# Hybrid decoder block on eight cores: the first norm's transposes done by DMA from chunk 2 on

**Profile.** How to read it: one execution, slowest core, us unless ns; L and a number is a source line. 1 busy time by engine, 2 the same in 40 slices (tenths; PEclk the granted TensorE clock), 3 DMA queues, 4 the chain that set the end, 5 groups by cost and what they waited for, 6 DMA issues and landing times.

```text
span 2931.5 us, 50681 instructions; the slowest of 8 cores (2918.7 to 2931.5 us)
## 1 busy us (share of the span) xinstructions
PE 2771.7 (95%) x15366; PEld 1323.2 (45%) x15366; DVE 1808.1 (62%) x3886; ACT 1357.1 (46%) x2234; POOL 383.9 (13%) x746
## 2 busy tenths in 40 slices
PE   3469799999999999999999999999999999999997
PEld 1234344444444444444444444444444444444443
DVE  2656757667575666757566675756667475666653
ACT  4365343544545354454535445453544545354442
POOL 0021110202002020200202020020202002020101
PEclk9779999999999999999999999999999999999999
DMA  9989855544545554454545445455544545555354
GB/s 281 322 277 312 248 168 155 166 143 141 173 140 173 155 166 144 141 173 140 173 155 166 144 141 173 140 173 155 166 144 141 173 139 175 155 166 151 116 151 140
DMA packets 188168, 502.35 MB, mean 171 GB/s; under 512 B 21568, under 2 KB 21824, under 8 KB 187904
## 3 DMA queue, kind: packets, MB, share of 16 engines
q1 hardware_dynamic: 163584, 412.33, 47.0%
q0 software_dynamic: 24320, 86.78, 8.0%
HBM read 443.45 MB, written 55.57 MB: 170 GB/s over the span
## 4 chain that ended last, share of the span: by engine, by line
PE 88%; DMA 5%; issue 2%; ACT 2%; DVE 2%; SPq 0%; POOL 0%; DVEq 0%; ACTq 0%; POOLq 0%
PE ps L641 20%; PE ps L657 20%; PE ps L677 20%; PE ps L550 15%; PE ps L623 7%; DMA sb_fT<-ada_w_l 2%; PE ps L527 2%; PE ps L583 1%; PE ps L598 1%; PE ps L560 1%; DMA sb_wdn<-wdn_bf 1%; PE ps L536 1%; ACT sb_hTm L731 1%; PE ps L606 0%; DVE sb_a1b L1027 0%
## 5 line engine op out<-in xcount | busy, mean ns | idle before, releaser
L677 PE MATMUL ps<-sb_wdn,sb_fT 128*128 128x512 bf16 x2816 | 677.8, 381 | 2.1 <-DMA sb_wdn<-wdn_bf 1.8
L641 PE MATMUL ps<-sb_hTf,sb_wsu 128*128 128x512 bf16 x2816 | 665.3, 380 | 8.2 <-DVE sb_a1b L1027 5.0
L657 PE MATMUL ps<-sb_hTf,sb_wsu 128*128 128x512 bf16 x2816 | 663.5, 379 | 0.0
L1017 DVE SCALAR_TENSOR_TENSOR sb_a1b<-ps,sb_pack,sb_a1b 128x511 f32<-128x511 f32 x352 | 263.0, 747 | 408.0 <-ACT sb_a1b L795 407.9
L550 PE MATMUL ps<-sb_hTm,sb_wsi 128*128 128x512 bf16 x2176 | 503.2, 380 | 9.5 <-ACT sb_wsi L710 4.6
L657 PEld LDWEIGHTS ps<-sb_hTf,sb_wsu 128*128 128x128 bf16 x2816 | 275.7, 98 | 332.9 <-issue 2.6
L641 PEld LDWEIGHTS ps<-sb_hTf,sb_wsu 128*128 128x128 bf16 x2816 | 271.7, 98 | 323.9 <-issue 16.9
L677 PEld LDWEIGHTS ps<-sb_wdn,sb_fT 128*128 128x128 bf16 x2816 | 258.6, 98 | 301.8 <-issue 37.0
L795 ACT ACTIVATE sb_a1b<-ps,sb_pack 128x512 f32<-128x512 f32 x352 | 270.8, 769 | 176.3 <-PE ps L641 175.3
L550 PEld LDWEIGHTS ps<-sb_hTm,sb_wsi 128*128 128x128 bf16 x2176 | 212.9, 98 | 269.7 <-issue 16.4
L692 ACT ACTIVATE sb_junk<-sb_xin 128x1024 bf16<-128x1024 f32 x192 | 202.3, 1054 | 204.6 <-DVE sb_xin L1001 162.5
(11 more groups left out here) (125 smaller groups left out, 2676.4 us busy)
## 6 DMA issues: line engine op xcount, KB each, us to landing
sb_wsu<-wup_bf SPq DMA_DIRECT2D x660, 256.0 KB, 2.9
sb_wdn<-wdn_bf SPq DMA_DIRECT2D x150, 512.0 KB, 3.7
sb_wsi<-ws_bf SPq DMA_DIRECT2D x135, 512.0 KB, 3.5
out<-sb_xin POOLq DMA_DIRECT2D x64, 512.0 KB, 4.1
sb_xin<-x POOLq DMA_DIRECT2D x52, 512.0 KB, 8.1
sb_xin<-w_up_l SPq DMA_DIRECT2D x24, 512.0 KB, 10.4
wup_bf<-sb_wsu POOLq DMA_DIRECT2D x44, 256.0 KB, 7.8
sb_xin<-w_down_l SPq DMA_DIRECT2D x22, 512.0 KB, 6.9
```

Source lines behind the costliest of these rows:

```text
L641: ins = e.matmul(ps[t % 2][:, :], lhsT=wsu[n % NWU][:, 0, kc, :], rhs=hTf[:, kc, :], start=kc == 0, stop=kc == 7)
L657: ins = e.matmul(ps[2 + j % 2][:, :], lhsT=wsu[n % NWU][:, 1, kc, :], rhs=hTf[:, kc, :], start=kc == 0, stop=kc == 7)
L677: ins = e.matmul(ps[tt][:, :], lhsT=fT[:, j, tt * 128:(tt + 1) * 128], rhs=wdn[w % NWD][:, j - DB[b][0], :], start=j == 0, stop=j == NJ - 1)
L1017: e.scalar_tensor_tensor(out=a[:, 1:T], in0=gate[:, 0:T - 1], scalar=fw[:, j, 1:2], in1=a[:, 1:T], op0=ALU.mult, op1=ALU.add).then_inc(dv_ ...
```

**Old kernel.**

- time, median of 3 runs: 2927.8 us (2927.43 to 2928.68)
- the profiled execution's own time: 2933.06 us
- its span, slowest core: 2931.5 us (cores 2918.7 to 2931.5)
- mean granted TensorE clock: 0.978 to 0.983 on the eight cores
- TensorE busy: 2771.7 us, 95%
- VectorE busy: 1808.1 us, 62%
- ScalarE busy: 1357.1 us, 46%
- TensorE in the chain that ended last: 88%
- DMA: 502.35 MB, mean 171 GB/s

**Computes.**

```python
# x (8, 8192, 1024) f32; D_IN = 2304; D_FF = 2816; window 128; 8 query and 2 key/value heads of 64
h = rms_norm(x, norm1_g) * (1.0 + sc1) + sh1          # first norm: scale and shift per channel
proj = h @ w_in + b_in                                # input projection
q, k, v, gb, gc, xs = split(proj)
y_attn = sliding_window_attention(rope(q), rope(k), v, sinks)
y_conv = gc * causal_dwconv3(gb * xs, conv_w)
x = x + g1 * (concat(rms_norm(y_attn), rms_norm(y_conv)) @ w_o)
h = rms_norm(x, norm2_g) * (1.0 + sc2) + sh2          # second norm
gate, val = split(h @ w_up)
f = silu(causal_dwconv3(gate, ffn_conv_w, ffn_conv_b)) * val
out = rms_norm(x + g2 * (f @ w_down), final_norm_g)
```

**Patch.** From chunk 2 on, TensorE leaves out the t1 transposes. SyncE's queue issues one DMA transpose for each 128 tokens of xn instead, as soon as VectorE has written them, straight into hTm (128 partitions x 8 blocks x 128 tokens). ScalarE waits for all four of a chunk (64 counts on the new semaphore) and applies scale and shift to hTm in place. Chunks 0 and 1 and the second norm are as before.

```diff
--- before.py
+++ after.py
@@ -29,6 +29,7 @@
 NB = len(DB)
 ATT = 17
 WO_FROM = 12
+T1_DMA = 2
 A_KIND = ["q", "q", "q", "q", "k"] + ["xs", "gb", "gc"] * 4
 ROPE_AT = {4: 0, 7: 1, 10: 2, 13: 3, 16: 4}
 
@@ -303,6 +304,7 @@
 
         pe_ada = sem("pe_ada")
         pe_n1 = sem("pe_n1")
+        d_t1 = sem("d_t1")
         pe_n2 = sem("pe_n2")
         pe_win = sem("pe_win")
         pe_ss = sem("pe_ss")
@@ -511,7 +513,7 @@
                                            rhs=w[:, kc, :], start=kc == 0, stop=kc == 7)
                     ins.then_inc(pe_ada, 1)
                 elif kind in ("t1", "t2"):
-                    if t == 4:
+                    if t == 4 or kind == "t1" and c >= T1_DMA:
                         continue
                     p = t
                     if kind == "t1":
@@ -717,19 +719,19 @@
                         continue
                     p = t - 1
                     if kind == "t1":
-                        bank, hT, ac, sh, done = N1_BANK[p], hTm, a1c, modc[:, 0:8], ac_h1
-                        q.wait_ge(pe_n1, 4 * c + p + 1)
+                        bank, hT, ac, sh, done, by_dma = N1_BANK[p], hTm, a1c, modc[:, 0:8], ac_h1, c >= T1_DMA
+                        q.wait_ge(*((d_t1, 64 * (c - T1_DMA + 1)) if by_dma else (pe_n1, 4 * c + p + 1)))
                         q.wait_ge(dv_mod, 3)
                         q.wait_ge(pe_wo, 8 * c)
                     else:
-                        bank, hT, ac, sh, done = WO_BANK[p], hTf, a2c, modc[:, 16:24], ac_h2
+                        bank, hT, ac, sh, done, by_dma = WO_BANK[p], hTf, a2c, modc[:, 16:24], ac_h2, False
                         q.wait_ge(pe_n2, 4 * c + p + 1)
                         q.wait_ge(dv_mod, 6)
                         q.wait_ge(pe_val, NJ * c)
                     for f in range(2):
                         fb = 2 * p + f
-                        e.activation(out=hT[:, fb, :], in_=psb[bank][:, f * 512:(f + 1) * 512], func=AF.Identity,
-                                     bias=sh[:, fb:fb + 1], scale=ac[:, fb:fb + 1]).then_inc(done, 1)
+                        e.activation(out=hT[:, fb, :], in_=hT[:, fb, :] if by_dma else psb[bank][:, f * 512:(f + 1) * 512],
+                                     func=AF.Identity, bias=sh[:, fb:fb + 1], scale=ac[:, fb:fb + 1]).then_inc(done, 1)
                 elif kind == "win":
                     a = t - 1
                     if 0 <= a < 17:
@@ -1247,6 +1249,11 @@
                             load_tile(n)
                     elif t == len(PIECES) - 1:
                         e.dma_start(out=gfin_b[:], in_=gfin_d[0:1, :].partition_broadcast(128)).then_inc(d_gfin, 16)
+                if kind == "n1" and t >= 2 and c >= T1_DMA:
+                    tt = t - 2
+                    q.wait_ge(pe_wo, 8 * c)
+                    q.wait_ge(dv_xn, 8 * c + tt + 1)
+                    e.dma_start_transpose(out=hTm[:, :, tt * 128:(tt + 1) * 128], in_=xn[:, tt, :]).then_inc(d_t1, 16)
                 if kind == "win" and t < 17 and t % 2 == 0:
                     ahead("wi", load_wi, 9 * c + t // 2 + NWI)
                 elif kind == "up":
```

**Forecast.** The prediction took TensorE to set the pace, busy for 79.82 of 80 us. A landing of 6.5 us against a break-even of 3.7 loses 2.8 us a chunk, times 14 is 39 us: 2967 us, range 2912 to 3045.

**Effect.** The edit cost 1.9% of the run time.

The change makes the kernel slower: the ratio to the kernel before is 1.0187 (95% interval 1.0144 to 1.0230), 2928.24 x 1.0187 = 2983 us, 55 us more (by the interval, 42 to 67). The profiled execution took 2979.23 us.

A forecast was written before the change was run, and what follows sets the result against it.

The forecast's parts named there:

- That TensorE would save about 25 us: First norm's 32 transposes a chunk on TensorE: about 1.8 us removable, 25 us over the 14 chunks from chunk 2 on.
- That the saving would be lost because ScalarE must wait for the landing: Up projection: ScalarE's gate eviction follows four scale-and-shift operations (2.9 us), which wait until all four DMA transposes have landed.
- That the landing would take 6.5 us from the last normalised tile, and break even at 3.7: DMA transposes' landing L after the last normalised tile: estimated 6.5 us; at 3.7 the gate eviction starts as before.
- the prediction's own sum: Each changed chunk: a landing L longer than 3.7 us costs L - 3.7; at 6.5 us, 2.8 us lost.
- The prediction's best case: The transpose lands as fast as a plain load, L = 2.9 us, giving back 0.8 us for each chunk, 2916 us.
- The prediction's 39: Total loss forecast in us: 2.8 us for each chunk, times 14 chunks.
- Late weight loads as a small further cost: SyncE's queue: weight loads may wait behind a transpose; small further costs called possible, no size given.

**Why the prediction was right in direction and low in size.**

**That TensorE would save about 25 us.** Right, a little low: with the first norm's transposes left out on every engine from chunk 2 on, the kernel took 0.9895 of the time before (0.9874 to 0.9916), 31 us less.

**That the saving would be lost because ScalarE must wait for the landing.** Right, and it is the main cause of the measured 1.0187 (1.0144 to 1.0230, 55 us slower). ScalarE works in order. In each of the 14 changed chunks its first scale-and-shift operation stood for the DMA transposes (74.2 us in all), and the up projection's gate evictions stood behind it; the gate matmuls then waited 55.1 us for VectorE where they had waited 5.0. With all DMA transposes kept, but ScalarE working on idle tiles without that wait (its scale and shift left out of the result), the kernel took 0.9904 of the time before (0.9883 to 0.9925): the wait is worth 83 us, 5.9 us a chunk, more than the whole loss. The transposes' own cost, by queue and traffic, is the difference of the last two ratios, 3 us, not distinguishable from none.

**That the landing would take 6.5 us from the last normalised tile, and break even at 3.7.** Nearly right. Over the 14 chunks it took 5.9 us in the mean (4.7 to 7.0), read from the end of VectorE's last normalised tile to ScalarE's first scale and shift. In the stretch at 1290 us the 5.9 us were about 1.0 until the issue, since SyncE's queue was busy with loads, and 4.9 from issue to ScalarE's start. By the prediction's own sum this is 5.9 - 3.7 = 2.2 us lost a chunk, 31 us in all. Taken from the trace the wait cost less than that: 50 us of added idle time at the gate matmuls (55.1 less 5.0) less the 31 us saved is 19 us, 1.4 a chunk. The break-even of 3.7 us had been read from a single chunk. The Trainium skill, "Advanced Engine Details and Errata", section "X-Bar Transpose (TRN2)", says that transposing DMAs on this chip are as fast as regular ones. This case doesn't quite bear it out: 256 KB landed in a median of 4.0 us where a plain load of that size took 3.1, and held SyncE's queue for 1.25 us where a load held it for 0.32 (the transpose reads SBUF and the load HBM, so the two differ in more than the transposing). The prediction's best case, a transpose that lands like a plain load, would still have had to add the issue delay, 1.0 us in that stretch: 2.9 + 1.0 = 3.9, already past 3.7.

**The step that was missing: the clock.** The sum priced a stall as its length. But after 3.57 us of idle TensorE the granted clock was 0.51 for the next 3.4 us, and the gate's eight matmuls took 3.53 us where they take 1.89, about 1.7 us more. All 14 stalls had such a slow stretch behind them, 27.6 us in all (my estimate, from the granted clock in the 6 us behind each), 2.0 a chunk. So on the core that was read, 50 us of added idle time and 28 of slow matmuls, less 31 saved, make 47 us; the two profiled spans differ by 46 us (2977.7 less 2931.5). The measured ratio says 55, with an interval of 42 to 67. The prediction's 39 came near partly by luck: it had the wait, net of the saving, too large (2.8 us a chunk where it was 1.4) and the clock's part at nothing. That the clock's part is real shows in the kernel in which TensorE did the 32 transposes of a chunk too, for nobody: in 7 of the 14 chunks the clock stayed at 1.00 (in one of them idle 1.43 us, 1.89 us for the eight matmuls), and with 448 more transposes the kernel was no slower, at a ratio of 1.0131 (1.0101 to 1.0160) to the kernel before.

**Late weight loads as a small further cost.** Right as a warning, and it depends on the order. They stood for 2.0 us in the changed kernel. With t1 and the input projection placed some 5 us later, which removes most of ScalarE's wait, the kernel took 0.9974 (0.9961 to 0.9988), and gate matmuls waited 15.6 us for weight loads behind transposes in the same queue on the core that was read (6.6 to 9.2 on three others of the same execution). The later order by itself, on the kernel before, costs 0.29% (1.0029, 1.0017 to 1.0041), so placing the two steps later turned the loss of 1.87% into a gain of 0.55% against the same order without DMA transposes. That fits the rule in the Trainium skill, "DMA: Bandwidth & Descriptors", section "Rules for kernel authors", to issue a DMA early and wait for its semaphore late; here the runs agree, with 5 us or so as the distance that was wanting. The late loads are large enough to be the remaining 15 us (31 less 16), as no gate matmul of the kernel before waits for a load in that order; no run took them away alone, so this is not shown.

**What to carry to other kernels.**

Work taken off the busiest engine comes back as a gain only if the engine that consumes the result can reach it in order without holding what stands behind it: look at what else that engine's program has after the new wait, and give a DMA that replaces engine work its whole time (issue delay in its queue, then landing) before the first wait. If a stall lets TensorE idle, price the stall and the slow matmuls behind it; in this case 50 us of added idle time brought some 28 us of slow matmuls with it. An order tuned for the old producer has to be moved with the new one, and a control with the new order on the old kernel tells what the move itself costs.

**What the hardware showed that I had not expected.**

- ScalarE's scale and shift was no faster from SBUF: the 128x512 bf16 operation took a median of 800 ns in place in hTm, and 780 ns from PSUM, in the same run:

```profile
L733 ACT ACTIVATE sb_hTm<-sb_hTm,sb_modc,sb_a1c x112: 797/800/814, 415.9 to 2697.3; 128x512 bf16<-128x512 bf16 x112
L733 ACT ACTIVATE sb_hTm<-ps,sb_modc,sb_a1c x16: 767/780/809, 49.9 to 221.6; 128x512 bf16<-128x512 bf16 x16
```

- 1056 small packets for each transpose, beside a DMA share of some 0.5, cost next to nothing in time (0.9904 against 0.9895).
- Adding 448 transposes to TensorE did not slow the changed kernel (1.0131 against 1.0187, with overlapping intervals): they filled idle time, and in 7 of 14 chunks the clock stayed at full speed.
- The length of an idle stretch did not by itself tell whether the granted clock would fall: in that same kernel it fell after 2.01 us and stayed at 1.00 after 2.60 us.
